# Row-by-row operands for the up products of a hybrid decoder step, and the samples' query copies on another engine

### Which function is being tuned?

```python
hn = rms_norm(x, norm1)
proj = hn @ w_in                       # q, k, v, index q/k/w, conv b/c/x, two gates
...                                    # rope; index scores, top-k, sparse attention -> a; short conv -> b
mixed = jax.nn.sigmoid(ga) * (a @ w_pa) + jax.nn.sigmoid(gb) * (b @ w_pb)
x = x + mixed @ w_o
hn2 = rms_norm(x, norm2)
ua, ub = jnp.split(hn2 @ ffn_up, 2, axis=-1)
ua_c, ffn_new = causal_dwconv(ua, ffn_prev, ffn_conv_w)
x = x + (jax.nn.silu(ua_c) * ub) @ ffn_down
```

### Which lines change?

Three things move; no arithmetic is added or left out. First, `samples` goes from VectorE to ScalarE. Second, of the operands of P1, P5, P2 and of the sums t1 to t4, one row is made in each step of the w_o products from row 1 on, on ScalarE, GpSimd and VectorE, and the first block's weight sums and weight residuals come one row earlier; for this the store of rows 0 to 3 becomes four stores, each waited for on its own. Third, the inverse roots: VectorE takes the sums ahead of P6's residuals and ends the root ahead of P7's, ScalarE writes the diagonals ahead of P4's roundings and into another buffer (the one that held the squares' total), and waits there no longer for the residuals of P6 and P7. Besides, c21 of the first block stands ahead of two weight sums.

```diff
@@ gate_stage, ScalarE
+                act.wait_ge(zeroed, 1)
+                for u in range(1, G):
+                    samples(u)
                 high(G)
+                samples(G)
@@ gate_stage, VectorE
-                dve.wait_ge(zeroed, 1)
                 for x in range(G):
                     low(x)
-                    if x:
-                        samples(x)
...
                 dve.wait_ge(roped_last, 1)
-                samples(G)
                 low(G)
@@ mix_and_ffn_stage
-    diagonal = [x[:, 1, 128 * t:128 * t + 128] for t in range(8)] + [x[:, 2, 0:128]]
+    diagonal = [total[:, 128 * t:min(128 * t + 128, TOK)] for t in range(NT)]
@@ SyncE
         def keep(k):
             sp.wait_ge(x_added, k + 1)
+            if k < 4:
+                after(sp, kept_a, 16 * k)
...
                 j = n - PA
+                if j >= KB - 2:
+                    keep(j - KB + 2)
...
-        sp.wait_ge(x_added, KB // 2)
-        sp.dma_start(core.xsave.ap()[:, 0:TW * KB // 2], x[:, 0:KB // 2, :].rearrange("p k t -> p (k t)"))\
-            .then_inc(kept_a, 16)
+        keep(2)
+        keep(3)
@@ ScalarE, inside the loop over rows j
-            if j == 5:
-                act.wait_ge(kept_a, 16)
...
+            if 1 <= j <= 4:
+                k = j - 1
+                act.wait_ge(kept_a, 16 * (k + 1))
+                act.wait_ge(squared, k + 1)
+                act.activation(x[:, k, :], x[:, k, :], ACT.Copy, scale=core.gains[:, k, 1:2]).then_inc(gained, 1)
+                act.wait_ge(gained, k + 1)
+                hi_op("P1", k)
+                hi_op("P5", k)
+            if j in (4, 5):
+                hi_op("P2", j - 4)
-        hi_op("P2", 2)
-        hi_op("P3", 0)
         act.wait_ge(ready, 2 * KB - 1)
         for name in ("P1", "P5", "P2"):
             hi_w(0, name)
+        hi_op("P2", 2)
+        hi_op("P3", 0)
@@ ScalarE, behind it
-        for k in range(3):
-            hi_op("P4", k)
-        inverse_roots(act, None, core, rooted, own)
-        act.wait_ge(totalled, KB)
-        hi_w(0, "P4")
         act.wait_ge(own, ROOT_LINKS)
-        act.wait_ge(o_lo["P6"], 4)
-        act.wait_ge(o_lo["P7"], 4)
@@ GpSimd
+        pool.wait_ge(x_in, 16)
         for n in range(PA + 3, loads):
             wm.lo(pool, n, n % 3)
-        pool.wait_ge(x_in, 16)
...
+            if n > PA + 3:
+                lo_first("P1", n - PA - 4)
+                lo_first("P5", n - PA - 4)
@@ VectorE, inside the loop over rows j
+            if 1 <= j <= 4:
+                t1(j - 1)
+            if j in (4, 5):
+                k = j - 4
+                if k:
+                    t4(0)
+                lo_x("P2", k)
+                t3(k)
+                t2(k)
...
@@ VectorE, the second block
             convolve(j - 1, 1)
+            c21(j - 1)
             if j == 1:
                 weight_sum(2, 0)
                 weight_sum(2, 1)
-            c21(j - 1)
```

More of the change, by code:

```diff
@@ L1502, in high, with samples @@
                     act.activation(hd.kqh[head_of(u)], of_rope(u)[0], ACT.Copy, scale=1.0 if u else -1.0).then_inc(hi, 1)
+                def samples(u):
+                    g = head_of(u) - 1
+                    for v in range(NKV):
+                        half, at = slice(64 * v, 64 * v + 64), 16 * v + 4 * g
+                        act.activation(hd.qs[half, :, at:at + 4],
+                                       of_rope(u)[0][half, TP:TOK].rearrange("p (b t) -> p b t", t=DS), ACT.Copy)
                 for m in range(third):
@@ L1668, in low @@
                         dve.tensor_tensor(lo, head, high, ALU.subtract)
[L1670 to L1676, removed]
                 masks(dve, find, turn)
@@ L2505, in keep @@
             sp.wait_ge(x_added, k + 1)
-            sp.dma_start(core.xsave.ap()[:, TW * k:TW * (k + 1)], x[:, k, :]).then_inc(kept[k], 16)
+            if k < 4:
+                after(sp, kept_a, 16 * k)
+            sp.dma_start(core.xsave.ap()[:, TW * k:TW * (k + 1)], x[:, k, :]).then_inc(kept[k] if k >= 4 else kept_a, 16)
         def fetch_down(n):
@@ L2884, in _ @@
         hi_w(0, "P6")
+        inverse_roots(act, None, core, rooted, own)
         for k in range(4):
@@ L2899, in _ @@
                 .then_inc(diagonal_ok, 1)
+        for k in range(3):
+            hi_op("P4", k)
+        act.wait_ge(totalled, KB)
+        hi_w(0, "P4")
         hi_op("P4", 3)
@@ L3041, in _, with lo_first @@
         mix(KB - 1)
+        def lo_first(name, k):
+            t = 4 * UP.index(name) + k
+            pool.wait_ge(o_hi[name], k + 1)
+            pool.tensor_tensor(opl[t][:], x[:, k, N1] if name == "P1" else opr[t][:], oph[t][:].bitcast(F32), ALU.subtract)\
+                .then_inc(o_lo[name], 1)
+        pool.wait_ge(x_in, 16)
         for n in range(PA + 3, loads):
             wm.lo(pool, n, n % 3)
-        pool.wait_ge(x_in, 16)
[L3045 to L3050, removed]
+            if n > PA + 3:
+                lo_first("P1", n - PA - 4)
+                lo_first("P5", n - PA - 4)
         def x_reload(s):
@@ L3180, in _ @@
                 add_up(j)
-            if j == 5:
[L3182 to L3188, removed]
+            if 1 <= j <= 4:
[7 more added lines that the diff above has]
+                t2(k)
+            if j == 5:
+                dve.wait_ge(wm.lo_done, loads)
+                dve.wait_ge(ready, 2 * KB - 2)
+                for y in range(4):
+                    weight_sum(0, y)
             if j == 6:
+                for name in ("P1", "P5", "P2"):
+                    lo_w(0, name)
                 lo_x("P2", 2)
@@ L3193, in _ @@
                 t2(2)
[L3194 to L3203, removed]
+                t4(1)
+                t4(2)
         lo_x("P3", 1)
@@ L3303, in _ @@
         pair_q(0)
-        for k in range(4):
-            lo_t("P6", k)
-        lo_w(0, "P6")
         take_sums(dve, core, summed, taken)
@@ L3310, in _ @@
         for k in range(4):
-            lo_t("P7", k)
-        lo_w(0, "P7")
+            lo_t("P6", k)
+        lo_w(0, "P6")
         dve.wait_ge(rooted, 1)
@@ L3320, in _ @@
         root.link(dve.scalar_tensor_tensor(core.inv, core.root, 1.5, core.inv, ALU.add, ALU.mult))
+        for k in range(4):
+            lo_t("P7", k)
+        lo_w(0, "P7")
         t4(3)
```

### What did one profiled run look like?

How to read it: one execution, slowest core, us unless ns; L and a number is a source line. 1 busy time by engine, 2 the same in 40 slices (tenths; PEclk the granted TensorE clock), 3 DMA queues, 4 the chain that set the end, 5 groups by cost and what they waited for, 6 DMA issues and landing times.

```text
span 1857.8 us, 30831 instructions
## 1 busy us (share of the span) xinstructions
PE 1717.0 (92%) x12025; PEld 1619.4 (87%) x12025; DVE 1266.9 (68%) x2316; ACT 682.3 (37%) x1207; POOL 347.6 (19%) x232
## 2 busy tenths in 40 slices
PE   4959999899999869988779989999999999999997
PEld 4834999899999857766569988999999999999997
DVE  4373766788888968967444268777777776664564
ACT  3253011121211245665542145333333333554453
POOL 0544143222222341222326220000000000000000
PEclk7989999999999979999989999999999999999999
DMA  8133211122222031344637312222222222776553
GB/s 263 46 93 93 57 48 39 55 67 93 78 89 64 5 110 53 134 137 136 206 116 259 105 40 88 70 77 86 81 70 73 89 71 89 257 238 201 162 180 114
DMA packets 161878, 201.28 MB, mean 108 GB/s; under 512 B 20057, under 2 KB 123449, under 8 KB 161201
## 3 DMA queue, kind: packets, MB, share of 16 engines
q1 hardware_dynamic: 142884, 125.91, 22.5%
q0 software_dynamic: 13888, 54.02, 8.7%
q10 hardware_dynamic: 4978, 19.59, 2.8%
HBM read 163.27 MB, written 35.61 MB: 107 GB/s over the span
## 4 chain that ended last, share of the span: by engine, by line
PE 53%; DVE 4%; ACT 3%; issue 2%; DMA 1%; POOL 0%; DVEq 0%; ACTq 0%
PE ps L2303 23%; PE ps L2708 13%; PE ps L229 7%; PE ps L1894 3%; PE ps L1938 2%; PE ps L1876 2%; PE ps L1860 1%; PE ps L1949 1%; PE ps L1975 1%; DMA down_raw<-in_ffn_down 1%; ACT probs L2082 0%; PE ps L2696 0%; DVE probs_turned L2160 0%; DVE operand_lo L3172 0%; DVE up_P_lo L3134 0%
## 5 line engine op out<-in xcount | busy, mean ns | idle before, releaser
L229 PE MATMUL ps<-act_hi,w_hi 128*128 128x358 f32 (+1 forms) x1080 | 360.9, 334 | 11.8 <-POOL act_lo L464 5.2
L2303 PE MATMUL ps<-operand_hi,up_P_hi 128*128 128x268 f32 x1232 | 354.4, 288 | 8.9 <-issue 6.8
L229 PE MATMUL ps<-act_lo,w_hi 128*128 128x358 f32 (+1 forms) x1080 | 354.7, 328 | 0.0
L229 PE MATMUL ps<-act_hi,w_lo 128*128 128x358 f32 (+1 forms) x1080 | 353.7, 328 | 0.0
L2303 PE MATMUL ps<-operand_lo,up_P_hi 128*128 128x268 f32 x1232 | 353.4, 287 | 0.0
L2303 PE MATMUL ps<-operand_hi,up_P_lo 128*128 128x268 f32 x1232 | 353.2, 287 | 0.0
L2303 PEld LDWEIGHTS ps<-operand_hi,up_P_hi 128*128 128x128 f32 x1232 | 234.0, 190 | 9.4 <-issue 7.0
L2303 PEld LDWEIGHTS ps<-operand_lo,up_P_hi 128*128 128x128 f32 x1232 | 233.6, 190 | 0.0
L2303 PEld LDWEIGHTS ps<-operand_hi,up_P_lo 128*128 128x128 f32 x1232 | 233.4, 189 | 0.0
L229 PEld LDWEIGHTS ps<-act_hi,w_hi 128*128 128x128 f32 (+1 forms) x1080 | 204.4, 189 | 14.2 <-issue 11.8
L229 PEld LDWEIGHTS ps<-act_lo,w_hi 128*128 128x128 f32 (+1 forms) x1080 | 205.0, 190 | 1.2
(11 more groups left out here) (421 smaller groups left out, 3114.9 us busy)
## 6 DMA issues: line engine op xcount, KB each, us to landing
down_raw<-in_ffn_down SPq DMA_DIRECT2D x132, 256.0 KB, 3.0
w_raw<-in_w_in SPq DMA_DIRECT2D x32, 512.0 KB, 3.8
w_raw<-in_ffn_up SPq DMA_DIRECT2D x48, 256.0 KB, 3.4
inner_save<-xt SPq DMA_DIRECT2D x22, 536.0 KB, 2.7
xt<-in_ffn_up SPq DMA_DIRECT2D x40, 256.0 KB, 3.3
inner_raw<-inner_save SPq DMA_DIRECT2D x44, 192.0 KB, 3.8
x_save<-xt SPq DMA_DIRECT2D x1, 4296.0 KB, 13.1
mix_b<-row ACTq DMA_DIRECT2D x8, 537.0 KB, 3.6
```

Source lines behind the costliest of these rows:

```text
L229: last = pe.matmul(core.acc(out_set)[0:rows, c, :], w(k), b(k)[:, c * CH:(c + 1) * CH], start=(i == 0 and n == 0), stop=(i == kblocks - 1 ...
L2303: last = pe.matmul(out[:, c, :], w[:, 128 * k:128 * k + 128], b(k)[:, cols], start=(name in OPENING and k == 0 and n == 0), stop=(k == 3 a ...
```

### What were the times without the change?

| | |
|---|---|
| time, three runs | 1855.33, 1863.91 (median), 1866.0 us |
| the profiled execution | 1859.58 us, span 1857.8 us |
| mean granted clock of TensorE | 0.965 |
| TensorE busy | 1717.0 us, 92% |
| VectorE busy | 1266.9 us, 68% |
| ScalarE busy | 682.3 us, 37% |
| GpSimd busy | 347.6 us, 19% |

### Faster or slower?

Run time went down by 0.67%.

| | before | after |
|---|---|---|
| time, median of 10 runs each | 1863.2 us (1855.33 to 1866.0) | 1849.95 us (1848.74 to 1852.86) |
| ratio, 95% interval | | 0.9933 [0.9923, 0.9943] |
| profiled execution: span, mean granted clock | 1857.8 us, 0.965 | 1846.9 us, 0.967 |

A forecast was written before the change was run, and what follows sets the result against it. TensorE, busy 1717.0 of 1857.8 us, was taken as the bound; 9.1 (second block's P7) plus 1.9 (gate stage) made 11.0 us, 1850.2 from the runs' mean of 1861.2. Forecast 1850 us, range 1846 to 1854.

The forecast's parts named there:

- P1's stop and the slow clock behind it: Before the first up product: TensorE's 6.75 us stop goes, and 1.9 us of slow clock behind it.
- The first block: P1 to P7: TensorE waits 0.6 us before P6 and 0.7 before the spread; VectorE idles 2.8 before the sums.
- The path that decides: VectorE from the second block's b weights to its u2 sum: P7 starts 9.1 us earlier, bounds 5.2 to 10.0.
- Rival (a): VectorE's path to the u2 sum hands the gain back, leaving 5.6 us: 1855.6 us; chance 0.25.
- The gate stage: Last head's add starts 1.9 us earlier without the copies on VectorE, from 0.35 to 2.1, counting in full.
- (b): Slower: several short stops keep TensorE at half clock from P6 on, 1864.7 us; chance 0.06.
- (c): P1 still waits because a store or GpSimd's queue delays an operand; only the gate term left, 1859; chance 0.05.

The follow-up runs named there:

- copies only: The kernel before with only the samples' eight query copies moved from VectorE to ScalarE in the gate stage; 1858.42 us, ratio 0.9979.
- copies late: The kernel before with the eight query copies still on VectorE, but all behind the sum of the last head; 1857.96 us, ratio 0.9972.
- the two delays: The changed kernel with VectorE's last-head product with sine made three or six times more ahead of the add; 1854.09 and 1858.09 us.
- root as before: The changed kernel with the inverse roots' order on VectorE and ScalarE put back as it was; 1847.21 us, ratio 0.9920.
- u2 early: The changed kernel with the second block's u2 sum moved ahead of the first block's convolution on VectorE; 1849.06 us, ratio 0.9926.

### Why was the prediction right?

**P1's stop and the slow clock behind it.** 8.65 us were forecast (6.75 and 1.9). From w_o's end to the feature sums it is 17.59 us before and 8.69 after: 8.90. The work moved into the w_o products cost nothing there, as forecast: from their start on the chain to their end they take 143.76 us now, against 144.98 before and 143.68 with the copies only.

**The first block.** The waits of 0.6 and 0.7 before P6 and the spread came as 0.47 and 0.23, VectorE's 2.8 before the sums as 2.77; ScalarE's table load ran ahead of its wait (1.28 us from 1106.89, its first root at 1110.54). P7 followed 1.8 us behind the spread's start.

**The path that decides.** VectorE waited 1.48 us for the b weights where 0.9 was taken, and 0.49 more between the first two weight sums, where before had 0.14. P7 started 8.86 us earlier against w_o's end; 9.1 was forecast, out of 5.2 to 10.0. The profile of before flatters this a little: copies only and copies late, with the same code in this stretch, have 50.58 and 51.11 where it has 51.93; its spread of the roots took 3.59 us behind a stop of 2.08, theirs 2.05 behind stops of 1.26 and 0.76. Against them the gain is 7.5 and 8.0. P1 of that block gained 10.88 (10.2 forecast), P7's wait became 4.01 (3.2). The slow clock behind it stayed, as said. From the feature sums to P7 the two kernels take 34.34 and 34.38 us (copies only and copies late, with the old order, 32.19 and 33.73): all that the new order of the roots gained for TensorE was handed back at the u2 sum, and more. Rival (a) named that place; beyond what the sum held, 0.24 us were lost there, not the 5.4 that lie between it and the forecast.

**The gate stage.** The add came 2.16 us earlier, with 1.9 taken out of 0.35 to 2.1. Head 3's split did stand behind GpSimd's earlier piece, which the prediction had left open: 2.90 us against 1.28 for the same shape. That agrees with the Trainium skill ("SBUF — State Buffer", section "SBUF: two separate sides"), by which VectorE and GpSimd lock a shared port pair for a whole instruction. But the split got through at 673.38, before TensorE's rotated head was there at 674.55 (672.48 + 2.07), so the wait fell on time that VectorE had to spare. The path is the one that the prediction gave, TensorE's head, then VectorE's pass with sine (done at 675.87), then the add. GpSimd's cosine, done at 675.74 (673.66 + 2.08), is only 0.13 us short of it; that it doesn't decide is seen from the two delays, of which the first three passes move the add by 3.93 us and the next three by 3.93 again.

**Rivals.** (b) needed half clock from P6 on: with stops of 0.47, 0.23 and 0.70 the windows give 1.00 from 1107 to 1142. The throttling by frequent small idle pieces that the Trainium skill reports ("TensorE: Matmul & The Clock Gate", section "A second HAM failure mode: psum-queue depth-cycling") isn't seen here. (c) fell with the chain's first two rows.

**The number.** 1850 was forecast from the profiled span less 11.0, lifted to the mean of the runs; the span fell by 10.9. The runs fell by 13.3, from a median 2 us higher than that mean: the copies' open 2 us and the level of before cancelled, by chance. The agreement of the spans is in part luck too: up to w_o's end this pair of profiles differs by 0.97 where 1.9 was forecast (the scatter of the stretches before and behind the gate stage took 1.19 of its 2.16), and 1.07 came from the down products, which the sum doesn't hold.

### What carries over to other kernels?

When TensorE waits for another engine, look first at where that engine idles in its queue and only then at the wait: shortening TensorE's 2.1 us wait by a new 2.8 us wait on the late engine cost 1.8 us, and a sum whose last operand was there six microseconds before its place in the queue (ScalarE's copy of P1 ends at 1134.97, the u2 sum starts at 1141.53) was worth 6 to 7 us together with its followers. Move such a group as a whole, for with the first of it moved alone the stop goes to the next (4.0 us became 3.5). And a small operation can cost far more than its own length by its neighbours: two copies of 0.18 us, queued while GpSimd's pieces ran, took 4.79. Moving the copies to a later place in the same queue gained as much as moving them to another engine, so try the place first.

### What did the runs show of the hardware?

How long TensorE stopped did not tell what its clock did next. Behind a stop of 2.86 us (root as before) six microseconds ran at half clock, behind one of 3.5 us (u2 early) none. The windows of the one, then of the other:

```profile
1140.00:1146.00 6.00, 5.92 (x26) 5.95 (x27) 6.00 (x10) 1.57 (x4) 0.00 (x0) 0.50 0.54 180
```

```profile
1147.20:1150.00 2.80, 2.75 (x22) 2.79 (x23) 2.80 (x4) 0.23 (x2) 0.00 (x0) 1.00 0.52 188
```

26 matmuls in 6 us against 22 in 2.8. Removing a stop was therefore worth its length and, in these runs, between nothing and about 3 us more.

A copy of 64x32 takes ScalarE 0.24 us (1.41 for six) and VectorE 0.18 (0.36 for two), and took VectorE 2.4 each where GpSimd's pieces ran at the same time (4.79 for two).
